# A two-layer hybrid decoder step on eight cores: the opening pass with all its x tiles in their own buffers and heads in another order, and a reordered last projection

## What was changed

In the opening pass the seven x tiles get a buffer each, four of them in memory that the main rows' x^T takes later, so that SyncE issues their loads without waiting. SyncE's queue brings ident and gvec first; ScalarE's brings wglow and the gate bias only. The heads are taken in the order 1, 2, 3, 0, the key weights of two heads share the first weight buffer, the value weights take the second, and head 0, the last, uses the value weights that the main pass loads anyway. The gate projection of the first head (PLG) moves in between the key projections, the second head's behind the key transposes. In the fourth attention group VectorE divides (OZ) ahead of its projection sum (H2A). The blocks after the first of the last projection turn over four PSUM banks in place of two; in the last block VectorE does the addition of slot s before the norm and scaling of slot s - 1, and the sum of the first three squares is taken once for all slots.

```diff
         ss0 = sbt("ss0", [128, 8], F32); ss1 = sbt("ss1", [128, 10], F32)
-        ss2 = sbt("ss2", [128, 10, 4], F32); ss3 = sbt("ss3", [128, 9, 4], F32)
+        ss2 = sbt("ss2", [128, 10, 4], F32); ss3 = sbt("ss3", [128, 9, 4], F32); ss3b = sbt("ss3b", [128, 9], F32)
         ARENA = (nc.sbuf_bytes_remaining - 1024) // 64 * 64
...
         A.setrange(P1, ARENA)
-        xf = [A.alloc([128, D], F32) for _ in range(2)] + [A.at(MT0, [128, D], F32)]
+        xf = [A.alloc([128, D], F32) for _ in range(2)] + [A.at(MT0, [128, D], F32)] + [A.at(R1 + 8192 * i, [128, D], F32) for i in range(4)]
         kdTp = A.alloc([128, 2, 896], BF16)
...
         PTILES = [(0, 1, 2, 3), (4, 5, 6)]
-        XF = {("p", t): f"xf{t % 3}" for t in range(7)} | {("m", n): f"xf{n % 2}" for n in range(10)}
+        XF = {("p", t): f"xf{t}" for t in range(7)} | {("m", n): f"xf{n % 2}" for n in range(10)}
         CHUNKS = [(0, 384), (384, 384), (768, 416)]
...
+        HP = (1, 2, 3, 0)
         WL = []
-        for kind, h in (("k", 0), ("k", 1), ("vp", 0), ("k", 2), ("vp", 1), ("k", 3), ("vp", 2), ("vp", 3)):
-            if kind == "k":
-                WL.append((("k", h), [(w_in_a[:, 1024 + 256 * h:1024 + 256 * (h + 1)], 0)], ("pkt", h, 1, 1)))
-            else:
-                WL.append((("vp", h), [(w_in_a[:, 2048 + 512 * h:2048 + 512 * (h + 1)], 0)], ("ps", h, 1)))
         for h in range(4):
...
         def tensor(e):
-            nbank = {"proj": 0, "tr": 0}
+            nbank = {"proj": 0, "tr": 0, "ob": 0}
             freed = {b: None for b in range(8)}
...
             def pick(kind, *key):
                 nbank[kind] += 1
-                BANK[key] = b = {"proj": (0, 1), "tr": (2, 3)}[kind][nbank[kind] % 2]
+                BANK[key] = b = {"proj": (0, 1), "tr": (2, 3), "ob": (2, 3, 4, 5)}[kind][nbank[kind] % (4 if kind == "ob" else 2)]
                 if freed[b]:
...
-            def PLG(h):
-                for dc in range(2):
+            def PLG(h, dcs=(0, 1)):
+                for dc in dcs:
                     for c, (c0, n) in enumerate(PCHUNKS):
...
                                 e.wait_ge(*at("glow", "p", t))
-                        e.matmul(psum[b][:, 0:n], lhsT=wgu[:, h * 256 + dc * 128:h * 256 + (dc + 1) * 128], rhs=glowTp[0:16, c0:c0 + n],
+                        e.matmul(psum[b][:, 0:n], lhsT=wgu[:, HP[h] * 256 + dc * 128:HP[h] * 256 + (dc + 1) * 128], rhs=glowTp[0:16, c0:c0 + n],
                                  start=True, stop=True).then_inc(*done("plg", h, dc, c))
...
             def PKT(h):
-                wt = wtile("k", h)
-                e.wait_ge(*at(f"w{WN['k', h] % 2}", "k", h))
+                e.wait_ge(*at(f"wk{h % 2}", "k", h))
                 for c, (c0, n) in enumerate(PCHUNKS):
                     for dc in range(2):
+                        wc = 256 * (h % 2) + dc * 128
                         b = take((0, 1, 4, 5)[2 * c + dc], "pkt", h, c, dc)
                         for k in range(15):
-                            e.matmul(psum[b][:, 0:n], lhsT=wt[:, k, dc * 128:(dc + 1) * 128], rhs=xTp[:, k, c0:c0 + n], start=k == 0, stop=False)
-                        e.matmul(psum[b][:, 0:n], lhsT=wt[:, 15, dc * 128:(dc + 1) * 128], rhs=xTp[:, 15, c0:c0 + n], start=False, stop=True).then_inc(*done("pkt", h, c, dc))
+                            e.matmul(psum[b][:, 0:n], lhsT=wbuf[0][:, k, wc:wc + 128], rhs=xTp[:, k, c0:c0 + n], start=k == 0, stop=False)
+                        e.matmul(psum[b][:, 0:n], lhsT=wbuf[0][:, 15, wc:wc + 128], rhs=xTp[:, 15, c0:c0 + n], start=False, stop=True).then_inc(*done("pkt", h, c, dc))
                         freed[b] = ("pkd", h, c, dc)
+                        if h == 0 and c == 0:
+                            PLG(0, (dc,))
...
             def PKN(h):
...
             def PS(h):
-                wt = wtile("vp", h)
-                e.wait_ge(*at(f"w{WN['vp', h] % 2}", "vp", h))
+                wt = wbuf[0 if h == 3 else 1]
+                e.wait_ge(*(at("w0", "v", 0) if h == 3 else at("w1", "vp", h)))
                 for dc in range(2):
...
             e.wait_ge(*at("cst", "first"))
-            e.wait_ge(*at("wglow",))
             for t in range(7):
                 XTR("p", t, 128, xbp[t])
+                if t == 1:
+                    e.wait_ge(*at("wglow",))
                 if t:
...
             e.wait_ge(*at("wgu",))
-            PLG(0)
             PKT(0)
-            PLG(1)
             for h in range(4):
                 PKN(h)
+                if h == 0:
+                    PLG(1, (0,))
                 XU(3 * h)
+                if h == 0:
+                    PLG(1, (1,))
                 if h < 3:
...
                     e.wait_ge(*at("oz", 3, s))
-                b = pick("proj", "ob", blk, s)
+                b = pick("ob" if blk else "proj", "ob", blk, s)
                 if T == 32:
...
             def act(out, in_, func, **kw):
...
-            for n, (dst, src) in enumerate(((ident, ident_d), (gvec, gvec_d), (wglow_f, wglow_d), (nbg, bgT_d))):
-                e.dma_start(out=dst[:], in_=src).then_inc(*dma("cst", "first" if n == 3 else n))
+            e.dma_start(out=wglow_f[:], in_=wglow_d).then_inc(*dma("wglow_f"))
+            e.dma_start(out=nbg[:], in_=bgT_d).then_inc(*dma("nbg"))
             e.wait_ge(*at("ss0",))
...
                             e.wait_ge(*at("pcum", h - 1, dc))
-                        act(gqp[:, dc, c0:c0 + n], psum[6 + c][:, 0:n], AF.Exp, scale=-1.0, bias=nbn[:, 2 * h + dc:2 * h + dc + 1]).then_inc(*done("pnle", h, dc, c))
+                        act(gqp[:, dc, c0:c0 + n], psum[6 + c][:, 0:n], AF.Exp, scale=-1.0, bias=nbn[:, 2 * HP[h] + dc:2 * HP[h] + dc + 1]).then_inc(*done("pnle", h, dc, c))
                     e.wait_ge(*at("pnle", h, dc, 1))
...
             def PS(h):
...
                     e.wait_ge(*at("ps", h, dc))
-                    act(Sf[:, h, dc, :], psum[4 + dc][:, :], AF.Copy).then_inc(*done("Sp", h, dc))
+                    act(Sf[:, HP[h], dc, :], psum[4 + dc][:, :], AF.Copy).then_inc(*done("Sp", h, dc))
...
             def values(h):
                 def V(i):
...
             for t in range(7):
-                SQ("p", t, 128, xf[t % 3], xbp[t], ss0, rs0)
+                SQ("p", t, 128, xf[t], xbp[t], ss0, rs0)
                 if t >= 2:
...
             PE_(0)
+            SQM(0)
             PEL(0)
-            SQM(0)
-            PE_(1)
-            PEL(1)
             for h in range(4):
                 PKN(h)
+                if h == 0:
+                    PE_(1)
                 SQM(3 * h + 1)
+                if h == 0:
+                    PEL(1)
                 glow_m(3 * h - 1)
...
                     if blk == 3:
-                        e.wait_ge(*at("rs3r", s))
-                        act(rs3[:T, s:s + 1], rs3[:T, s:s + 1], AF.Ln, scale=1.0 / D, bias=EPS).then_inc(*done("rs3l", s))
+                        e.wait_ge(*at("ss3b"))
+                        e.wait_ge(*at("ss3", 3, s))
+                        act(rs3[:T, s:s + 1], ss3[:T, s, 3:4], AF.Ln, scale=1.0 / D, bias=ss3b[:T, s:s + 1]).then_inc(*done("rs3l", s))
                         e.wait_ge(*at("rs3l", s))
...
             e.memset(ss3[:], 0.0).then_inc(*done("ss0"))
-            e.wait_ge(*at("cst", "first"))
-            e.tensor_scalar(out=nbn[:], in0=nbg[:], scalar1=-1.0, scalar2=None, op0=ALU.mult).then_inc(*done("nbn"))
-            e.tensor_copy(out=wglow[:], in_=wglow_f[:]).then_inc(*done("wglow"))
             e.wait_ge(*at("ss0",))
...
             for t in range(7):
-                scale("p", t, 128, xf[t % 3], xbp[t], rs0)
+                scale("p", t, 128, xf[t], xbp[t], rs0)
+                if t == 1:
+                    e.wait_ge(*at("cst", "first"))
                 if t:
                     XT("p", t - 1, 128, xTp)
+                if t == 1:
+                    e.wait_ge(*at("wglow_f"))
+                    e.tensor_copy(out=wglow[:], in_=wglow_f[:]).then_inc(*done("wglow"))
+                    e.wait_ge(*at("nbg"))
+                    e.tensor_scalar(out=nbn[:], in0=nbg[:], scalar1=-1.0, scalar2=None, op0=ALU.mult).then_inc(*done("nbn"))
             XT("p", 6, 128, xTp)
...
             pscan(0, 1)
+            scale_m(0)
             pkd(0)
-            scale_m(0)
-            pscan(1, 0)
-            pscan(1, 1)
             for h in range(4):
                 XT_m(3 * h)
+                if h == 0:
+                    pscan(1, 0)
+                    pscan(1, 1)
                 scale_m(3 * h + 1)
...
                         EV(*us.pop(0))
+                    if s:
+                        OZ(g, s - 1)
                     if g == 3 and s >= 2:
                         H2A(0, *HS[s - 2])
-                    if s:
-                        OZ(g, s - 1)
                     for u in us:
...
-            for blk in range(1, 4):
+            def Y(s, T):
+                e.wait_ge(*at("rs3", s))
```

(63 more changed lines are left out.)

## The program it belongs to

```python
def gla_layer(h, s0, g_norm, w_in, w_gate_up, b_gate, g_onorm, w_out):   # D = 2048, 4 heads, DK 256, DV 512
    xn = rmsnorm(h, g_norm)
    q, k, v, r, glow = jnp.split(xn @ w_in, ..., axis=-1)
    logg = log_sigmoid(glow @ w_gate_up + b_gate) / 16
    ...
    # per head, scanned over chunks: S = exp(b_last) * S + (k * exp(b_last - b))^T v
    o, S = gla_chunked(q * DK ** -0.5, k, v, logg, s0)
    return h + (rmsnorm(o, g_onorm) * silu(r)) @ w_out, S

def swa_layer(h, k, v, ..., g_norm, w_in, sinks, w_out):                 # 32 heads of 64, window 128
    q, z = jnp.split(rmsnorm(h, g_norm) @ w_in, 2, axis=-1)
    ...
    p = exp(s - m); denom = sum(p) + exp(sink - m)
    o = (p / denom) @ v
    return h + (o * silu(z)) @ w_out

y = rmsnorm(h, g_final)          # prompt: 4 x 2048 rows, sample: 32 x 8 rows
```

## The kernel as it stood

| what | value |
|---|---|
| time, median of 3 (lowest to highest) | 1344.95 us (1344.16 to 1346.1) |
| time of the profiled execution; its span | 1344.98 us; 1343.4 us |
| TensorE (PE) busy | 1243.4 us, 93% |
| VectorE (DVE) busy | 564.2 us, 42% |
| ScalarE (ACT) busy | 557.6 us, 42% |
| PE busy in the first four and the last two of 40 slices, in tenths | 3 7 7 9 and 9 3 |
| chain that ended last | PE 84%, ACT 5%, issue 5%, DVE 3%, DMA 2% |
| DMA busy, tenths, first four and last two slices | 7 8 6 6 and 5 6 |
| GB/s moved, first four and last two slices | 202 163 126 120 and 155 224 |

### Profiler output for the unedited kernel

The page is one execution under the profiler, slowest core; times in us unless marked ns, Lnnn a source line. Parts: engine busy times, 40 slices in busy tenths (PEclk is TensorE's granted clock), DMA queues, the critical chain, the costliest instruction groups (busy, mean ns, idle before and its releaser), DMA issues.

```text
span 1343.4 us, 23562 instructions; the slowest of 8 cores (1339.1 to 1343.4 us)
## 1 busy us (share of the span) xinstructions
PE 1243.4 (93%) x8506; PEld 671.9 (50%) x8506; DVE 564.2 (42%) x954; ACT 557.6 (42%) x1143; POOL 100.4 (7%) x132
## 2 busy tenths in 40 slices
PE   3779999999999999999999999999999999988993
PEld 2446676453455346445534444456655555533441
DVE  3435442125613542461256445532244555553245
ACT  5544432406524550652353333421246474673221
POOL 0010011000100000010001111100000000000001
PEclk9689999999999999999999999999999999999997
DMA  7866785744754284456438888637644344463856
GB/s 202 163 126 120 159 136 79 116 64 91 157 79 64 77 157 64 79 134 87 67 76 190 185 177 188 143 54 129 88 61 78 52 78 61 64 118 88 153 155 224
DMA packets 117015, 153.98 MB, mean 115 GB/s; under 512 B 5544, under 2 KB 91112, under 8 KB 114680
## 3 DMA queue, kind: packets, MB, share of 16 engines
q0 software_dynamic: 90256, 90.74, 43.7%
q1 hardware_dynamic: 25208, 61.09, 15.5%
q10 hardware_dynamic: 1440, 0.65, 0.2%
HBM read 197.78 MB, written 29.10 MB: 169 GB/s over the span
## 4 chain that ended last, share of the span: by engine, by line
PE 84%; ACT 5%; issue 5%; DVE 3%; DMA 2%; ACTq 1%; DVEq 0%; POOL 0%; SPq 0%; POOLq 0%
PE ps L343 25%; PE ps L663 16%; PE ps L507 9%; PE ps L619 7%; ACT arena L753 4%; PE ps L425 4%; PE ps L402 4%; PE ps L698 2%; PE ps L356 2%; PE ps L437 2%; PE ps L628 2%; PE ps L344 2%; DVE arena L1075 1%; DVE arena L1078 1%; PE ps L373 1%
## 5 line engine op out<-in xcount | busy, mean ns | idle before, releaser
L1075 DVE TENSOR_TENSOR arena<-ps,arena 128x512 f32<-128x512 f32 (+8 forms) x344 | 193.0, 568 | 501.7 <-PE ps L508 151.2
L753 ACT ACTIVATE arena<-arena 128x512 bf16<-128x512 f32 (+9 forms) x363 | 264.7, 751 | 316.2 <-DVE arena L1075 236.9
L343 PE MATMUL ps<-sb_wbuf,arena 128*128 128x512 bf16 (+1 forms) x1710 | 389.7, 380 | 4.1 <-DVE arena L1075 4.1
L753 ACT ACTIVATE arena<-ps 128x512 bf16<-128x512 f32 (+8 forms) x343 | 175.9, 552 | 346.3 <-PE ps L344 117.3
L343 PEld LDWEIGHTS ps<-sb_wbuf,arena 128*128 128x128 bf16 (+1 forms) x1710 | 163.6, 98 | 203.1 <-issue 16.8
L663 PE MATMUL ps<-arena,sb_wbuf 128*128 128x384 bf16 (+1 forms) x1440 | 230.0, 313 | 0.0
L663 PEld LDWEIGHTS ps<-arena,sb_wbuf 128*128 128x128 bf16 x1440 | 138.4, 98 | 83.0 <-issue 12.0
L507 PE MATMUL ps<-arena,sb_wbuf 128*128 128x384 bf16 (+1 forms) x720 | 128.1, 330 | 0.0
L1075 DVE TENSOR_TENSOR arena<-ps,sb_gvec 128x512 bf16<-128x512 bf16 (+4 forms) x142 | 105.1, 776 | 54.5 <-PE ps L357 33.9
L1075 DVE TENSOR_TENSOR arena<-arena 128x1024 bf16<-128x1024 bf16 (+3 forms) x120 | 72.8, 613 | 64.5 <-ACT arena L753 60.1
L619 PE MATMUL ps<-sb_wbuf,arena 128*128 128x512 bf16 x432 | 99.7, 381 | 0.0
(11 more groups left out here) (112 smaller groups left out, 865.1 us busy)
## 6 DMA issues: line engine op xcount, KB each, us to landing
sb_wbuf<-w_in_a POOLq DMA_DIRECT2D x24, 1024.0 KB, 16.6
arena<-xw SPq DMA_DIRECT2D x16, 1024.0 KB, 8.7
sb_wbuf<-w_in_b POOLq DMA_DIRECT2D x16, 1024.0 KB, 14.7
sb_wbuf<-w_in_a POOLq DMA_DIRECT2D x24, 512.0 KB, 19.6
arena<-xw SPq DMA_DIRECT2D x36, 256.0 KB, 7.5
arena<-st_in SPq DMA_DIRECT2D x16, 512.0 KB, 13.5
ssamp<-arena SPq DMA_DIRECT2D x16, 512.0 KB, 2.8
sb_wbuf<-w_out_a POOLq DMA_DIRECT2D x8, 1024.0 KB, 16.5
```

The costliest lines, as they stand in the source:

```text
L343: e.matmul(psum[b][:T, 0:nco], lhsT=xTt[:, k, c0:c0 + T], rhs=wt[:, k, wc:wc + nco], start=k == 0, stop=False)
L753: return e.activation(out=out, in_=in_, func=func, **kw)
L1075: return e.tensor_tensor(out=out, in0=in0, in1=in1, op=op)
```

## Forecast, written ahead of the run

The prediction took the matmul engine to bound the hardly touched middle, with the change acting at both ends, where it waits. 13 + 9 - 2.5 = 19.5 us faster gave 1325.5 us, range 1317 to 1334.

## On the chip

The edit saved 1.6% of the run time.

| what | before | after |
|---|---|---|
| time, median (lowest to highest), 4 runs each on one chip | 1345.37 us (1344.16 to 1346.1) | 1323.55 us (1322.73 to 1323.89) |
| span of the profiled execution | 1343.4 us | 1322.1 us |
| PE busy; last slice of 40, tenths | 1243.4 us; 3 | 1233.8 us; 5 |
| DMA busy, first two and last slice, tenths | 7 8 and 6 | 9 9 and 8 |

The ratio is 0.9838, with a 95% interval of 0.9821 to 0.9855: 21.8 us faster.

The account below looks back on a forecast made before the run.

Parts of the forecast that it names:

- Opening, 13 us: Opening pass: second key projection starts near 70.5 us where it started at 83.52, 13 us gained and carried on by the heads.
- its two terms: Opening pass: seventh x tile some 3.5 us earlier with seven buffers; first key projection not waiting for gates, another 6.
- The second term: Opening pass: the first key projection no longer waits for the gates, worth another 6 us.
- the earlier norm: Opening pass: the main rows' first norm is ready sooner, so second key projection starts near 70.5 us; no size of its own.
- the weights: Opening pass: the shared value weights save a transfer that nobody waited for.
- Last block, 9 us: Last block: with the addition first, matmuls set the pace instead of 4.77 us a slot; 9 us gained after the stores.
- both terms: Last block: nine slots save about 10.5 us; the stores take 1.5 of it back.
- Fourth group, 2.5 us slower: Fourth attention group: ScalarE's 1.91 us idle a step becomes near 2.4 with the division first; seven steps lose about 2.5 us.

## Review

### Why the prediction was right in its size and wrong in three of its reasons

**The main cause.** The kernel became 21.8 us faster (1345.4 to 1323.6 us) because TensorE waits less at its two ends. In the opening pass three parts (seven x buffers, the first head's gate projection behind the first keys, the main rows' norm ahead of the second head's gates) are worth 12 us together: with all three put back the kernel took 1335.4 us. In the last block VectorE's addition ahead of the previous slot's norm is worth 8 us: with the old order alone put back it took 1331.5 us. The forecast was 1325.5 us.

**Opening, 13 us: right as a sum, wrong in its two terms.** The forecast had the seventh x tile land 3.5 us earlier, held back by the weight load that now competes. It landed 9 us earlier, at 31.5 us in place of 40.65. What came only 3 us earlier was its scaling (43.4 to 40.3), because ScalarE, which squares the tiles, scales some and copies the projected gates in between, reached its square at 37.66, after it had waited 1.96 us for TensorE's gate projection. With three buffers again the tile landed at 38.15 us, 6.7 later, and the kernel took 1325.7 us, 2.2 more. So the number was near in part by luck and the limit was another: the engines that consume the tiles, no longer their arrival.

The second term, 6 us for a first key projection that no longer waits for the gates, fell. The projection does start 6 us earlier, but with the gates put back in front it started 6 us later and the kernel took 1323.2 us, the same. In the changed kernel the 6 us are spent at once. TensorE waits 2.8 us for the multiplication of the first head's keys, which stands behind the scans, ScalarE's norm of the first main rows and its exponentials. Its granted clock falls to a mean of 0.64 from 61 to 69.4 us. The first 14 matmuls of the second key projection take 5.21 us, where with the gates in front they take 3.18 us. 3.18 us for 14 matmuls of 512 columns is the 2.4 GHz level, granted clock 1.00; 5.21 is mostly the 1.2 GHz one, granted clock 0.50 up to 73.5 us. Nor were the gates alone what held the first key projection: before it, ScalarE issues six loads of constants for some 4 us (51.7 to 55.7 us in the kernel before) ahead of its first exponential of the gates. The clock costs something in either order: with the gates in front it is the first key projection that begins low (4.73 us for its first 14 matmuls, 3.19 in the changed kernel). The Trainium skill, "TensorE: Matmul & The Clock Gate", section "What's actually happening", says that the default state is the throttled one and that activity releases it. The rows agree on the release: the clock is 1.00 in the gapless first key projection, 0.50 from 63.9 to 73.5 us, behind the wait, and 1.00 again from there. The default state no run here shows: over the first 16 us, without a matmul, the row has 1.00.

**What the forecast passed over inside the 13 us.** It named the earlier norm in half a sentence and gave it no term of its own. The old order of norm and second head's gates, put back alone, costs 4.5 us (1328.0 us), because ScalarE's copies that free the PSUM banks of the key transposes then stand behind the second head's gates, and the second key projection starts at 75.2 us in place of 69.4. And the terms do not add: 2.2, nothing and 4.5 us alone, 11.9 us together. From the start of the first key projection to that of the second it is 21.6 us in the changed kernel and 17.7 with the gates in front, which so win back 3.9 of their 6 us. With the norm late it is 27.1 us, and with all three put back 25.5: there the late gates win back only 1.6 of 8. I read it so that gates and norm fit under the key matmuls only while the norm comes early; no pair of parts was put back to show it. Head order, shared weights and early constants hold what is left, 0.5 us by the start of the output projection, as forecast for the weights.

**Last block, 9 us: right, with its mechanism.** Slots went from 4.77 to 3.45 us, the pace of the matmuls. Four PSUM banks with the old order left them at 4.77 us. From the block's first matmul to the last scaling the time fell from 47.7 us (1290.1 to 1337.9) to 36.3 us (1277.15 to 1313.46), 11.4 us less, where 10.5 was forecast. The stores took back 3.1: from the last scaling to the end it is 8.6 us where it was 5.5. The forecast had 1.5, so both terms were too small, and the difference, 8.3, came out near 9. The transfers of both tails in 40 slices, first after (1284 to 1322 us), then before (1297 to 1344 us):

```profile
DMA  3037076768979899999999999999999999995100
GB/s 99 0 69 201 6 272 213 136 138 205 272 218 272 198 321 347 319 244 360 397 425 403 388 345 371 336 336 328 336 354 379 349 341 354 392 405 220 47 0 0
```

```profile
DMA  2004888788969897989999639912991199107300
GB/s 85 0 0 82 181 274 338 242 211 265 373 232 187 204 326 272 246 214 335 350 389 397 261 132 366 376 49 91 383 376 56 49 383 390 70 0 160 63 0 0
```

Before, the stores left gaps between slots; after, they run without one at some 330 to 425 GB/s, and they queue: a store of 1 MB takes 10.2 us to land in the median in place of 7.3, the last one 6.0 in place of 2.9. The Trainium skill, "DMA: Bandwidth & Descriptors", section "Issuing engines are not separate DMA queues", says that transfers of all issuing engines interleave on the same 16 DMA engines; the trace agrees: while GpSimd's stores run without a gap, the residual pieces that SyncE loads take 9.1 us to land in place of 5.8, and one addition waits 0.87 us for its piece.

**Fourth group, 2.5 us slower: this step failed.** The forecast priced an attention step with the division ahead of the sum and took seven of them. The price of a step was right: 6.76 us in place of 6.33, ScalarE idle 2.34 us in place of 1.91. The entry and the exit of the group were left out. From the group's first scores to the third step's product with the values it takes 15.7 us in place of 17.0, because that product no longer waits for the first sum, and from there to the last product 39.5 us in place of 38.2. Together that is 55.2 us both times. Behind the group the last two tiles of the projection's first block took 4.6 us in place of 6.3, at clock 1.00 against 0.81 in that stretch. With the sum ahead of the division again the steps took 6.33 us, the clock behind the group was 0.77, and the kernel took 1324.1 us: the same within what is measured. The clock behind the group is no sure gain of the change. The stretch from the projection's first matmul to the end of its first block took 49.0 to 49.5 us on all eight cores of the changed kernel; but in the five kernels that differ from it only in the opening or in the last block, 14 of 40 cores took 50.8 to 51.2, as all cores did before (50.6 to 50.9). So 1.5 us of the measured gain are in part luck.

**The sum.** 13 + 9 - 2.5 made 19.5 us. Measured by stage, in the mean of the cores, it is 12.0 + 9.0 + 1.5, less 2.1 in the first output projection, which the forecast did not have. That the total came so near is in part luck: the loss in the fourth group did not come, and another took its place.

**What stays open.** In the changed kernel the chain of six of the eight cores waits 11.8 to 12.8 us for a piece of x in the first block of the first output projection. From its start to its last slot this block takes 40.4 to 44.2 us over the eight cores (39.9 to 40.4 before), 42.2 in the mean in place of 40.1. The kernel that differs only in the fourth group, with the same program up to there, shows 40.1 to 41.9, 40.6 in the mean, so much of this is scatter. But the other five are at 40.9 to 41.5 in the mean, and none of the seven is as short as before. A loss of about 1 us may belong to the change; no run settles it.

### What to carry to other kernels

When a wait on a load is taken away, look at which engine consumes what it brings: its own queue of work says how much of the earlier arrival comes through. Parts of one reordering can hide each other, so that costs measured one by one (6 to 7 us here) fall short of what they give together (12 us): put back all of them once. A pace per step prices the middle of a loop only; its first and last pass, and the clock behind it, can cancel the difference.

### What was new about the hardware

A 6 us later start of TensorE's first long run cost nothing, because the stretch behind that run then took 3.9 us in place of 8.4, and the next run met a granted clock of 1.00 (12.1 us for the same 64 matmuls) in place of 0.85 (14.2 us). So TensorE's wait of 2.8 us between the two projections cost its length and about 2 us more in the second. All eight cores of either kernel show it, 1.00 against 0.78 to 0.88.
